# Differential attention: the factor of the second half's exponentials formed on GpSimd instead of VectorE

**Trace summary.** The page is one execution under the profiler, slowest core; times in us unless marked ns, Lnnn a source line. Parts: engine busy times, 40 slices in busy tenths (PEclk is TensorE's granted clock), DMA queues, the critical chain, the costliest instruction groups (busy, mean ns, idle before and its releaser), DMA issues.

```text
span 3053.2 us, 39831 instructions
## 1 busy us (share of the span) xinstructions
PE 2927.5 (96%) x15873; PEld 2498.9 (82%) x15873; DVE 1687.8 (55%) x2280; ACT 988.2 (32%) x1367; POOL 106.8 (3%) x150
## 2 busy tenths in 40 slices
PE   6999999999999999999888999999999988899999
PEld 5888787979788888789777888888888967788887
DVE  5656655444456676564486454554555248554444
ACT  3333333232333222332265231221223226433222
POOL 0000000000001100000000000000000000000000
PEclk8999999999999999999989999999999989999999
DMA  6333344545233544333430212232322141122332
GB/s 236 116 125 113 113 151 138 171 117 159 78 118 117 182 148 128 101 105 97 119 75 15 83 42 90 84 96 90 96 76 78 56 119 47 56 77 84 104 104 73
DMA packets 270000, 319.00 MB, mean 104 GB/s; under 512 B 25324, under 2 KB 236668, under 8 KB 269853
## 3 DMA queue, kind: packets, MB, share of 16 engines
q1 hardware_dynamic: 243676, 232.83, 24.9%
q0 software_dynamic: 19456, 72.00, 7.7%
q10 hardware_dynamic: 6720, 12.06, 1.2%
HBM read 294.05 MB, written 11.27 MB: 100 GB/s over the span
## 4 chain that ended last, share of the span: by engine, by line
PE 83%; DVE 6%; ACT 3%; DVEq 2%; SPq 2%; issue 2%; DMA 2%; ACTq 0%
PE psum L593 24%; PE psum L594 24%; PE psum L595 24%; PE psum L989 2%; SPq L549 2%; PE psum L759 1%; PE psum L805 1%; PE psum L1001 1%; DVE w_lo L1824 1%; DVE dneg L2300 1%; DVE n_t L1812 1%; DMA ada<-in_w_ada 1%; PE psum L873 1%; DMA raw<-in_w_ff 1%; DVE sba L2311 1%
## 5 line engine op out<-in xcount | busy, mean ns | idle before, releaser
L1824 DVE TENSOR_TENSOR w_lo<-raw,w_hi 128x2048 fp32r<-128x2048 f32 (+1 forms) x244 | 435.3, 1784 | 426.9 <-ACT w_hi L1209 314.3
L593 PE MATMUL psum<-hs_hi,w_hi 128*128 128x512 f32 x1632 | 649.7, 398 | 15.6 <-DVE hs_lo L1816 6.0
L594 PE MATMUL psum<-hs_hi,w_lo 128*128 128x512 f32 x1632 | 639.4, 392 | 0.0
L595 PE MATMUL psum<-hs_lo,w_hi 128*128 128x512 f32 x1632 | 639.2, 392 | 0.0
L593 PEld LDWEIGHTS psum<-hs_hi,w_hi 128*128 128x128 f32 x1632 | 308.8, 189 | 90.7 <-issue 14.4
L595 PEld LDWEIGHTS psum<-hs_lo,w_hi 128*128 128x128 f32 x1632 | 308.6, 189 | 66.0
L594 PEld LDWEIGHTS psum<-hs_hi,w_lo 128*128 128x128 f32 x1632 | 309.1, 189 | 62.6 <-issue 1.2
L1878 DVE SCALAR_TENSOR_TENSOR ada_acc<-ada_raw,csil,ada_acc 128x512 f32<-128x512 f32 x392 | 279.8, 749 | 44.9 <-DMA ada_raw<-in_w_ada 25.5
L593 PE MATMUL psum<-mid_hi,w_hi 128*128 128x512 f32 x768 | 299.7, 390 | 0.0
L594 PE MATMUL psum<-mid_hi,w_lo 128*128 128x512 f32 x768 | 299.1, 390 | 0.0
L595 PE MATMUL psum<-mid_lo,w_hi 128*128 128x512 f32 x768 | 298.8, 389 | 0.0
(11 more groups left out here) (354 smaller groups left out, 4600.4 us busy)
## 6 DMA issues: line engine op xcount, KB each, us to landing
raw<-in_w_in SPq DMA_DIRECT2D x56, 1024.0 KB, 5.2
ada_raw<-in_ada_w POOLq DMA_DIRECT2D x96, 512.0 KB, 4.3
raw<-in_w_ff SPq DMA_DIRECT2D x48, 1024.0 KB, 5.6
raw<-in_w_ff SPq DMA_DIRECT2D x96, 512.0 KB, 3.4
ada_raw<-in_w_ada POOLq DMA_DIRECT2D x32, 512.0 KB, 4.6
raw<-in_w_in SPq DMA_DIRECT2D x24, 512.0 KB, 4.6
ada<-in_w_ada SPq DMA_DIRECT2D x4, 2048.0 KB, 18.7
raw<-in_w_ret_out SPq DMA_DIRECT2D x16, 512.0 KB, 3.4
```

The lines of the kernel that those rows point to most:

```text
L593: pe.matmul(dst, lhi, rhi, start=start, stop=False)
L594: pe.matmul(dst, llo, rhi, start=False, stop=False)
L595: return pe.matmul(dst, lhi, rlo, start=False, stop=stop)
L1824: dve.tensor_tensor(w_lo[par][:, 0:kt], raw[par][:, 0:kt], w_hi[par][:, 0:kt].bitcast(F32), ALU.subtract).then_inc(lo_done, 1)
```

**Old kernel.**

| | us |
|---|---|
| median of 3 runs | 3057.48 |
| lowest, highest | 3049.15, 3058.76 |
| the profiled execution | 3054.81 |
| its span, first to last instruction | 3053.2 |
| the attention stage in it, layer 0 | 1515.9 to 1598.4 |
| the attention stage in it, layer 1 | 2501.6 to 2567.7 |

**Task.**

```
def diff_attend(q1, q2, k1, k2, v, lam):
    scale = DIFF_QK_DIM ** -0.5
    s1 = jnp.einsum('bqhd,bkhd->bhqk', q1, k1).astype(jnp.float32) * scale
    s2 = jnp.einsum('bqhd,bkhd->bhqk', q2, k2).astype(jnp.float32) * scale
    p = jax.nn.softmax(s1, axis=-1) - lam * jax.nn.softmax(s2, axis=-1)
    return jnp.einsum('bhqk,bkhd->bqhd', p.astype(v.dtype), v)
```

**Change tried.** DVE's reciprocal, its multiplication and both drains are taken out of df_mix. In their place a new function on GpSimd, coefficients(l), waits for the same semaphore df_e2 and forms the factor in three instructions of 128 x 1 with a drain between them: d2 to the power -1, times d1, times lam. The last raises a new semaphore, df_coef, for which DVE waits before it mixes. The buffer drec now has one pair of numbers for even and one for odd items, and a constant -1 that a memset writes at the start of a stage. GpSimd's loop of weight loads is cut in two, so that coefficients(0) stands between loads 97 and 98, and coefficients(1) after the last.

```
                 def df_mix(i, it):
-                    dve.wait_ge(df_e2, i0 + i + 1)
-                    d1, d2 = (dden[:, it.group % 2, half, it.pos:it.pos + 1] for half in range(2))
-                    dve.reciprocal(drec[:, 0:1], d2)
-                    dve.drain()
-                    dve.tensor_scalar(drec[:, 1:2], drec[:, 0:1], d1, lam[:, l:l + 1], ALU.mult, ALU.mult)
-                    dve.drain()
+                    dve.wait_ge(df_coef, i0 + i + 1)
                     p1 = sba[i % 2][:, 0:it.keys]
-                    dve.scalar_tensor_tensor(out=p1, in0=sbb[i % 2][:, 0:it.keys], scalar=drec[:, 1:2], in1=p1,
+                    dve.scalar_tensor_tensor(out=p1, in0=sbb[i % 2][:, 0:it.keys], scalar=drec[:, i % 2, 1:2], in1=p1,
                                              op0=ALU.mult, op1=ALU.add).then_inc(df_comb, 1)
...
-            loads(wada2[1], 0, 80, 12)
+            loads(wada2[1], 0, 80, 4)
+            for kp in range(2):
+                pool.wait_ge(ada_sum, 96 + kp - 1)
+                load_ada(wada2[1], 2048, kp, kp)
+
+            def coefficients(l):
+                its, i0 = att_items(l)[0:2]
+                pool.wait_ge(df_mx, i0 + 1)
+                pool.memset(drec[:, 2, 0:1], -1.0)
+                for i, it in enumerate(its):
+                    d1, d2 = (dden[:, it.group % 2, half, it.pos:it.pos + 1] for half in range(2))
+                    r_, c_ = drec[:, i % 2, 0:1], drec[:, i % 2, 1:2]
+                    pool.wait_ge(df_e2, i0 + i + 1)
+                    if i == 0:
+                        pool.drain()
+                    pool.tensor_tensor(r_, d2, drec[:, 2, 0:1], ALU.pow)
+                    pool.drain()
+                    pool.tensor_tensor(c_, r_, d1, ALU.mult)
+                    pool.drain()
+                    pool.tensor_tensor(c_, c_, lam[:, l:l + 1], ALU.mult).then_inc(df_coef, 1)
+
+            coefficients(0)
+            for kp in range(2, 4):
+                pool.wait_ge(ada_sum, 96 + kp - 1)
+                load_ada(wada2[1], 2048, kp, kp % 2)
+            loads(wada2[1], 2560, 100, 7)
+            coefficients(1)
```

More of the change, by code:

```diff
@@ L291, in build @@
         dneg = at("dneg", [P, 2, 2], F32, Q2 + 38496)
-        drec = at("drec", [P, 2], F32, Q2 + 38528)
+        drec = at("drec", [P, 4, 2], F32, Q2 + 38528)
         dfk_lo = at("dfk_lo", [P, 2, S], F32R, Q2 + 12288)
@@ L391, in build @@
             sem(n_) for n_ in ("ln_stats", "ln_std_ready", "v_normed", "sgu_mm", "sgu_out"))
-        (df_s, df_split, df_mx, df_e1, df_e2, df_comb, df_t, df_pt, df_pv, df_out, ss_ready, ystd_ready, yd_ready, df_hi,
+        (df_s, df_split, df_coef, df_mx, df_e1, df_e2, df_comb, df_t, df_pt, df_pv, df_out, ss_ready, ystd_ready, yd_ready, df_hi,
          nqz_ready, qz_zero, nqzhi_done, nk_hi, nk_split) = (
-            sem(n_) for n_ in ("df_s1", "df_split", "df_max", "df_e1", "df_e2", "df_comb", "df_t", "df_pt", "df_pv", "df_out",
+            sem(n_) for n_ in ("df_s1", "df_split", "df_coefficient", "df_max", "df_e1", "df_e2", "df_comb", "df_t", "df_pt", "df_pv", "df_out",
                                "df_squares", "df_std", "df_normed", "df_hi", "nqz_ready", "qz_zero",
```

**Predicted.** The prediction took TensorE with ScalarE to set the item period, VectorE costing only at group boundaries. Boundaries 3.2 plus 256-key items 0.2 gave +3.4 us on a median of 3057.48: 3060.9 us, range 3052 to 3081.

**After the run.** Run time stayed within half a per cent, up by 0.48%.

The changed kernel takes **3070.38 us** (median of 11 runs, 3062.94 to 3079.55), the kernel before 3055.0 in 11 runs taken beside them. The ratio is 1.0048, with a 95% interval of 1.0034 to 1.0063: slower by some 14.7 us. The forecast was 3060.9 us, +3.4 over before, with a range of 3052 to 3081, and a change too small to be told from none; this one is told, for its interval lies above 1. The profiled execution took 3065.18 us, with a span of 3063.5; in before it was 3054.81 and 3053.2.

The account below looks back on a forecast made before the run.

Parts of the forecast that it names:

- three loops: In 768-key groups: TensorE with ScalarE, 3.11 us per item; VectorE alone, 3.18 per item; the group boundary, costing 0.94.
- L: Time from ScalarE's second-half sum to the start of VectorE's mix: 0.78 us before, forecast 1.31 through GpSimd.
- boundary term: TensorE's wait at six 768-key group boundaries grows by 0.53 us each, 3.2 us in all.
- the sum: The forecast total: boundaries 3.2 us, 768-key items 0, 256-key items 0.2, together +3.4 us.
- What VectorE gives up: Reciprocal to mix on VectorE, 40 times 0.58 us, 23 in all; none of it reaches the end by itself.
- The queues: GpSimd's weight loads behind the cut: the third now stands behind the last factor, nothing is late, price 0.
- The first use: First call of freshly loaded GpSimd code might take some 6 us, some 2 left after hiding, making the total +5.4.
- Rivals 1 to 3: Other lengths of GpSimd's path: 1.79 to 3.2 us (chance 0.22), 5.83 by long drains (0.08), below 0.9 (0.10).
- Rival 1: GpSimd's path closes a two-item loop beyond 1.64 us, over +9.2 us in total from 1.79 on; chance 0.22.
- Rival 2: A GpSimd drain costs 2.46 us, making the path 5.83 and the kernel 73.8 us slower, 3131; chance 0.08.
- Rival 4: Longer boundary waits make TensorE's clock fall to 1.2 GHz, up to +38 us; chance 0.04.
- price per item: If TensorE's clock fell to 1.2 GHz, an item would cost some 1.6 us more, transposes and values taking twice their time.

Follow-up runs that it names:

- split: Changed kernel with ScalarE taking the second half first, so only one GpSimd multiplication stands behind the last sum; 3052.8 us, ratio 0.9989 to the kernel before.
- after_long: Changed kernel with three more multiplications and drains on GpSimd ahead of the last multiplication; 3087.2 us, ratio 1.0093 to the kernel before.
- before_wait: Kernel before with an additional reciprocal and multiplication, each with a drain, on VectorE ahead of the outputs at all six 768-key boundaries; 3067.9 us, ratio 1.0043.
- before_wait_one: Kernel before with an additional VectorE reciprocal and multiplication, each with a drain, ahead of the outputs at layer 1's third boundary alone; 3061.4 us, ratio 1.0016.
- after_mult: Changed kernel with GpSimd's power replaced by a multiplication, which alters the factor's value; 3061.3 us, ratio 1.0013 to the kernel before.
- after_warm_one: Changed kernel with eight repeated transposes in TensorE's wait at layer 1's third boundary alone; 3062.9 us, ratio 1.0019 to the kernel before.

**Why the prediction was right in part.**

- **The three loops** were read rightly. Transposes stay 3.11 us apart, the boundary moves one for one with L (L +0.55, wait +0.55, group +0.55; in split all three -0.34), and from the mix's start to the release it is 3.32 us in both kernels. The boundary term was 3.2 us, and the six waits grew by 3.44.
- **L** was 1.31 in the sum and 1.33 in the trace, but its parts were not. The power takes 0.55 us where I had taken 0.27, each multiplication 0.19 for 0.27, and a drain adds about 0.14 between two instructions, its hand-over included, for 0.20. The errors of +0.28, -0.16 and -0.12 cancelled, so that the right L was luck. The hand-over to VectorE, 0.04 us in the sum without a row, is 0.04 in the trace. The power over the whole span (ns minimum, median and maximum, first and last start):

```profile
L2518 POOL TENSOR_TENSOR drec<-dden,drec x40: 549/549/781, 1518.8 to 2564.8; 128x1 f32<-128x1 f32 x40
```

And the last multiplication:

```profile
L2522 POOL TENSOR_TENSOR drec<-drec,lam x40: 191/191/192, 1519.8 to 2565.8; 128x1 f32<-128x1 f32 x40
```

- **What VectorE gives up** was worth nothing, as said. It is busy 11.3 us in a group instead of 12.7; I had written 10.4, having taken off 4 x 0.58, with the idle time between the two instructions in it; they themselves are 0.42, and 0.08 of that lay under the end of the maxima before them.
- **The queues** cost nothing: the third weight load, in GpSimd's timeline, starts at 1691.42 where it started at 1691.49.

```profile
1691.42 0.75 POOL L2459 DMA_DIRECT2D ada_raw<-in_ada_w  x1 [96.51 <-DVE ada_acc L1878]
```

- **The first use** is not there. The Trainium skill (GPSIMD Engine Reference, Instruction dispatch) has some 6 us for the first call of freshly loaded code. In this trace the first power (at 1518.76) takes 0.57 us, L of the first item is 1.81, and the only trace of a load are two rows of about 10 ns. No run here shows such a load for these instructions, and the trace speaks against it:

```profile
L2518 POOLq MODIFY_POOL_CONFIG  x2: 8/10/11, 1518.7 to 1518.7; - x2
```

- **Rivals 1 to 3** did not come. Rival 1's mechanism is real, as after_long shows, but it wants an L above 1.64. Rival 2's drain of 2.46 us appears nowhere.
- **Rival 4 was the case, and I gave it 0.04.** This is the step that failed: "Layer 1's last stretch has 77% at 1.00, so I expect no fall." A busy share in a stretch that happens to be at full clock is no limit below which the clock would hold. In the changed kernel the group ahead of the fall has 11.83/14.36 = 82%, at 1.00, and during the fall TensorE is busy 87%, at 0.50. The share told nothing of where a fall would come. What the runs tie it to is the idle time at a boundary: with 0.58 us more of it and nothing else the mean clock fell from 0.9741 to 0.9701 (before_wait), and the falls at these boundaries stand behind single waits of 1.3 to 1.8 us (inside one of 1.60 in after_long). The earlier trace rows already had a stretch at 0.51, and a mean clock of 0.974 over 3053.2 us makes some 159 us at half the clock in the kernel before, so a fall was nothing rare. The price per item that I gave, 1.6 us, was right in kind (items 5.0 us apart instead of 3.10 in that stretch, 1.9 more), but the fall lasts 27.3 us, not the whole stage. It takes in the group's last four items, which come out 6.9 us later (from the boundary to the next branch's first matmul it is 18.90 us after and 11.96 before), and the start of the next branch, with the other 2.6 of the 9.5 us.
- **The sum** thus lacked a term, +10 us, beside the right +3.4. The time fell in the range only because that was kept wide for another rival, which is luck: the measured loss is four times the forecast one. One of the prediction's own signs of being wrong did come, a group of the earlier trace rows's kind at a clock below 1.00 (0.89).

**What to carry over.**

When a change lengthens a wait of a TensorE that is otherwise busy, read the granted clock just behind that wait and behind its neighbours, and price a fall as a term of its own: here 0.55 us more at six places cost 3 us by the path and about 10 by the clock. Where the factor of a row can be split, do what needs the early operand first and leave one instruction behind the last sum. Filling a boundary wait with repeated transposes can be worth trying on top of it: it took the changed kernel from 1.0048 to 1.0000 and split from 0.9989 to 0.9966, while on the kernel before its gain is within the noise. Look at the mean granted clock of all runs, not of the profiled one alone, for a fall comes in some executions and not in others.

**What the runs showed of the hardware.**

- **The clock.** Behind single idle times of 1.75, 1.41 and 1.39 us a TensorE at 1.00 drops to 0.50 for 27.3, 27.3 and 20.5 us (after, before_wait_one, after_mult), though it works on at 87% in that time. It need not: the changed kernel's waits of 1.37 us in layer 1 are followed by none in the same execution, one of 1.28 by 3.4 us, one of 1.36 in after_warm_one by 10.2. With eight transposes in the wait, 0.88 us of it being left, the profiled execution stays at 1.00 to the end of the group. The Trainium skill (TensorE: Matmul & The Clock Gate, A second HAM failure mode) tells of short idle times between groups of matmuls that let the clock swing between half and full; these rows show the swing, behind single waits and not only behind frequent ones.
- **GpSimd on 128 x 1**: a power 0.55 us, a multiplication 0.19, against 0.15 for VectorE's reciprocal and 0.27 for its multiplication by two operands. The next instruction behind a drain starts 0.14 us after the end of the one before it, and from ScalarE's sum to GpSimd it is 0.08.
- **Left open.** At layer 1's third boundary the outputs start 0.39 us later than elsewhere in six of the seven kernels that take the factor from GpSimd. They are on time in after_long, the seventh, and in all that form it on VectorE. The profile calls the gap "issue" (VectorE, changed kernel):

```profile
2555.44 0.17 DVE L2317 RECIPROCAL rden<-dden 128x4 f32<-128x4 f32 x1
2556.07 0.42 DVE L2320 TENSOR_TENSOR y_diff<-psum,rden 128x256 f32<-128x256 f32 x1 [0.46 <-issue]
```

It makes that wait 1.75 instead of 1.36 us, at the very place where the clock fell. Nothing that was run tells what it is. How often the clock falls in an execution is also known only through the means.
